# All v weight blocks staged ahead of the fifth frames, and the order of transposes around the second quarter changed

**Profile.** How to read it: one execution, slowest core, us unless ns; L and a number is a source line. 1 busy time by engine, 2 the same in 40 slices (tenths; PEclk the granted TensorE clock), 3 DMA queues, 4 the chain that set the end, 5 groups by cost and what they waited for, 6 DMA issues and landing times.

```text
span 278.8 us, 4648 instructions; the slowest of 8 cores (277.8 to 278.8 us)
## 1 busy us (share of the span) xinstructions
PE 257.1 (92%) x1768; PEld 141.1 (51%) x1768; DVE 179.4 (64%) x288; ACT 153.2 (55%) x271; POOL 59.1 (21%) x106
## 2 busy tenths in 40 slices
PE   4599979998999999999799899999999999999990
PEld 1486466655544554444466554545544544454440
DVE  1650443365499999999952595357573865657883
ACT  3355453987822398742199726825706543263374
POOL 1227461563400010006100002102202111121331
PEclk9999979999999999999999999999999999999998
DMA  6999999200699964428399039041426543536235
GB/s 174 309 317 357 324 313 359 71 1 2 104 142 177 212 104 112 78 76 174 97 159 179 12 52 315 11 153 75 152 75 228 161 156 138 167 153 209 95 150 226
DMA packets 23096, 44.37 MB, mean 159 GB/s; under 512 B 9665, under 2 KB 13377, under 8 KB 22946
## 3 DMA queue, kind: packets, MB, share of 16 engines
q1 hardware_dynamic: 21298, 38.90, 45.4%
q0 software_dynamic: 1488, 4.85, 11.3%
q10 hardware_dynamic: 288, 0.33, 0.3%
HBM read 38.00 MB, written 10.93 MB: 175 GB/s over the span
## 4 chain that ended last, share of the span: by engine, by line
PE 74%; ACT 11%; DVE 5%; DMA 5%; issue 2%; SPq 1%; POOL 1%; ACTq 0%; DVEq 0%
PE PS L377 69%; ACT WT L359 5%; DMA STG<-w_in 5%; PE PS L381 4%; DVE PL L373 3%; ACT HT L359 1%; SPq L356 1%; ACT HG L428 1%; ACT LNOT L359 1%; ACT SGP L359 1%; DVE PA L362 1%; DVE HG L373 1%; DVE XR L362 1%; POOL STAT L362 0%; ACT JUNKB L428 0%
## 5 line engine op out<-in xcount | busy, mean ns | idle before, releaser
L377 PE MATMUL PS<-HT,WIN 128*128 128x512 bf16 (+1 forms) x832 | 149.7, 338 | 5.0 <-ACT HT L359 3.7
L377 PEld LDWEIGHTS PS<-HT,WIN 128*128 128x128 bf16 x832 | 73.4, 103 | 69.7 <-ACT HT L359 3.6
L359 ACT ACTIVATE WT<-WTAB,PP 128x384 bf16<-128x384 f32 x64 | 33.6, 609 | 4.1 <-DMA WTAB<-wtab 4.1
L428 ACT ACTIVATE JUNKB<-XR 128x1024 bf16<-128x1024 f32 x12 | 12.7, 1057 | 41.7 <-DVE XR L362 41.7
L366 POOL TENSOR_SCALAR STAT<-STAT 128x1 f32<-128x1 f32 (+2 forms) x34 | 12.9, 380 | 106.2 <-ACT JUNKB L428 68.6
L362 DVE TENSOR_TENSOR XR<-PS,XR 128x512 f32<-128x512 f32 x32 | 22.0, 687 | 18.7 <-PE PS L377 18.6
L377 PE MATMUL PS<-WOUT,PL 128*128 128x512 bf16 x128 | 32.9, 379 | 0.0
L377 PE MATMUL PS<-WOUT,MIXC 128*128 128x512 bf16 x128 | 32.9, 379 | 0.0
L373 DVE SCALAR_TENSOR_TENSOR HG<-XA,STAT,GB 128x1024 bf16<-128x1024 f32 x16 | 21.2, 1326 | 17.5 <-POOL STAT L362 13.3
L359 ACT ACTIVATE HT<-PS 128x1024 bf16<-128x1024 bf16 x16 | 16.3, 1022 | 13.0 <-PE PS L381 13.0
L362 POOL TENSOR_TENSOR STAT<-STAT,NEGH 128x1 f32<-128x1 f32 (+2 forms) x34 | 19.9, 586 | 2.8
(11 more groups left out here) (107 smaller groups left out, 273.2 us busy)
## 6 DMA issues: line engine op xcount, KB each, us to landing
XA<-xp SPq DMA_DIRECT2D x16, 512.0 KB, 16.0
XR<-xp SPq DMA_DIRECT2D x16, 512.0 KB, 3.8
STG<-w_in SPq DMA_DIRECT2D x12, 512.0 KB, 16.5
yp<-XR SPq DMA_DIRECT2D x12, 512.0 KB, 2.6
vdram<-VST SPq DMA_DIRECT2D x4, 520.0 KB, 4.2
VS<-vdram SPq DMA_DIRECT2D x4, 520.0 KB, 6.7
WIN<-w_in POOLq DMA_DIRECT2D x2, 1024.0 KB, 16.2
WOUT<-w_out POOLq DMA_DIRECT2D x1, 2048.0 KB, 19.8
```

The lines of the kernel that those rows point to most:

```text
L359: S.op('act', lambda e: e.activation(out=out, in_=in_, func=func, **kw), reads=reads, writes=writes)
L377: S.op('pe', lambda e: e.matmul(out, lhsT=lhsT, rhs=rhs, start=start, stop=stop), reads=reads, writes=writes)
L428: S.op('act', lambda e: e.activation(out=junk, in_=xt, func=AF.Square, scale=1.0 / 32.0, accum_out=ss[0:npart, :]), reads=[xk, 'STAT'], wr ...
```

**Timings so far.**

| what | value |
|---|---|
| time, median of 3 | 279.7 us (279.62 to 279.82) |
| the profiled execution, its own time | 279.82 us |
| its span (slowest core; all cores 277.8 to 278.8) | 278.8 us |
| TensorE (PE) busy | 257.1 us, 92% |
| VectorE (DVE) busy | 179.4 us, 64% |
| ScalarE (ACT) busy | 153.2 us, 55% |
| GpSimd (POOL) busy | 59.1 us, 21% |
| TensorE's share of the chain that ended last | 74% |

**Task.**

```python
def mixer_layer(x, ...):
    h = rms_norm(x, norm_g)
    proj = h @ w_in                                   # (B, T, 2560)
    u, g_pool, v_a, v_b, g_conv = split(proj, 512 each)
    pooled = multiscale_pool(concat(pool_hist, u)) @ pool_mix * pool_scale
    pool_out = silu(g_pool) * pooled
    v = v_a * sigmoid(v_b)                            # GLU
    c = causal_dwconv(concat(conv_hist, v), dw_w, dw_b)
    c = silu(layer_norm(c)) @ pw_w + pw_b
    conv_out = silu(g_conv) * c
    return x + concat(pool_out, conv_out) @ w_out     # then a final rms_norm
```

**Modification.** All eight v weight blocks are now staged before tile 4's load, and cast in one row on GpSimd. The fourth v unit of quarter 0 moves up from behind the first two u tiles of quarter 1, and tile 4's transposes are put between its v_b and its v_a matmuls. From there each tile's transposes are called one tile ahead of the u matmuls, tile 8's ahead of the last u tile. Tile 11's transposes come ahead of the matmuls of `v_h`, the v of tile 'h'.

```diff
-        def v_unit(q, c):
+        def v_unit(q, c, between=None):
             acc, bk = proj(q, MVB + c)
+            if between is not None:
+                between()
             t = cnt['th'] % 2
...
-        for m in (0, 4, 1, 5, 2, 6):
+        for m in (0, 4, 1, 5, 2, 6, 3, 7):
             stage_win(m, 'sp')
         load_x(4)
         load_x(5)
-        stage_win(3, 'sp')
-        stage_win(7, 'sp')
         load_x(6)
         load_x(7)
...
-        for m in (0, 4, 1, 5, 2, 6):
+        for m in (0, 4, 1, 5, 2, 6, 3, 7):
             cast_win(m, 'pool')
         v_unit(0, 0)
         v_unit(0, 1)
         pre(4)
+        v_unit(0, 2)
         pre(5)
-        cast_win(3, 'pool')
-        cast_win(7, 'pool')
-        v_unit(0, 2)
-        trans(4)
-        trans(5)
+        v_unit(0, 3, lambda: trans(4))
         pre(6)
         utile, uout = u_tiles(1)
+        trans(5)
+        pre(7)
         utile(0)
-        utile(1)
-        pre(7)
-        v_unit(0, 3)
         for p in range(12, 14):
             load_x(p)
         trans(6)
+        utile(1)
         pre(8)
         trans(7)
+        utile(2)
         pre(9)
...
         cache_in()
-        utile(2)
+        trans(8)
         utile(3)
         pre('h')
         uout()
-        trans(8)
         pre(10)
         v_unit(1, 0)
         trans(9)
...
         trans(10)
+        trans(11)
         v_h()
-        trans(11)
         pre(13)
```

**Forecast.** TensorE's matmuls were taken to bound the kernel nearly everywhere; 5.4 us of standing or slow clock would become 3.2 us, a gain of 2.2 us, giving 277.5 us, range 276.2 to 279.6 us.

**Effect.** Change in run time: -0.29%.

The changed kernel takes 278.87 us (median of 20 runs, 278.24 to 281.4) against 279.74 us for the kernel before in the same series. The ratio is 0.9971 with a 95% interval of 0.9957 to 0.9985, so the kernel is faster by 0.8 us (0.4 to 1.2 us). A second series, timed later, gave 279.02 us and a ratio of 0.9986 (0.9967 to 1.0005). The profiled execution took 278.66 us, and its cores span 275.2 to 277.6 us; before, they spanned 277.8 to 278.8 us.

The account below looks back on a forecast made before the run.

Parts of the forecast that it names:

- 5.4 us of lost time to take away: Third v unit to u of quarter 2: TensorE waits 2.0, 0.6 and 1.1 us, plus 1.7 us for lower clock.
- Tile 4 lands later and is waited for by 1.2 us: Fourth v unit: tile 4 lands some 3 us later, ready at about 37.7 us; TensorE stands 1.2 us from 36.5 us.
- New waits of 1.0 us for tile 6 and 1.0 us for the u copies: Tile 6's frames come 1.0 us late on ScalarE; the next v unit waits 1.0 us for a bank.
- 1.1 us for tile 11's copy is covered: At `v_h`: its matmuls cover TensorE's 1.1 us wait for tile 11's copy.
- All of the saving reaches the end: Downstream of these matmuls, VectorE pooling included: all work starts from them, so the 2.2 us should reach the end.
- The clock: Around tile 4's wait: the granted clock holds over the shorter gap; before, mean 0.88 over 14 us cost about 1.7 us.

Follow-up runs that it names:

- the old order of loads: Changed kernel with v blocks 3 and 7 loaded behind tile 5 and cast behind tile 5's statistics: 281.33 us, ratio 1.0046.
- the last hunk alone: Kernel before with only tile 11's transposes moved ahead of the v of tile 'h': 278.54 us, ratio 0.9948.

**Why the prediction was right in direction and wrong in size.**

The prediction was 277.5 us (276.2 to 279.6), a gain of 2.2 us. Measured were 278.87 us and a gain of 0.8 us.

**Main cause.** The gain that was measured is that of one hunk, tile 11's transposes ahead of the v of tile 'h': alone it took the kernel to 278.54 us (ratio 0.9948), while all the rest without it took 279.41 us (ratio 0.9988, not told apart from 1). On an undisturbed core the hunk takes away 0.93 us of waiting for tile 11's copy and 0.31 us in which the weight loads of `v_h` stood for the copy of tile 'h'. The rest trades waits for waits: the matmuls stood 2.44 us before and 2.44 us after, up to the first v unit of quarter 1.

**The step that failed: 5.4 us of lost time to take away.** In the prediction's sum half of the 2.2 us came from tile 11's copy (1.1 us) and half from what lies ahead of it (4.3 us taken away, 3.2 us of new waits). The first half came, and the second did not: without the hunk the stretch from the first tanh to the u of quarter 2 became 0.2 us shorter. The prediction took 2.0 us of waiting for tile 5 and 1.7 us for a lower clock from the profile of the slowest core, core 6. Both belong to that core in that execution. On the other seven cores the wait was 1.2 us and the granted clock stayed at 1.00. Core 6 had begun about a microsecond ahead of them and met the load of tile 4's frames, so its longer wait gave back only that lead. The seven ended at 277.8 to 278.1 us and core 6 at 278.8 us, so all that core 6 lost beyond the others was worth 0.7 us of that execution's span, not the 2.5 us (0.8 of waiting and 1.7 of clock) that stood in the sum. With the sizes of a usual core, 1.2 + 0.6 + 1.1 us, the sum is 2.9 us, and another 0.7 us before the last u tiles, which the prediction left out.

**Tile 4 lands later and is waited for by 1.2 us.** It lands later, but by an uneven amount (its squares began at 32.0 to 35.6 us, against 31.1 to 31.8 us before), and no core waited for it in the first profile. The first tanh came at 26.9 to 29.0 us there, against 26.35 us on the core that was read, which gave the load time. On a core that starts early the wait exists: with the cache's doubling called later, one core with its first tanh at 26.63 us stood 1.35 us for tile 4. So too much was taken away and too much put back. With the usual core's 2.9 us taken away and its own 3.2 us put back, the prediction would have forecast a loss: that its direction came out right is in part luck.

**New waits of 1.0 us for tile 6 and 1.0 us for the u copies.** Right: 1.2 and 0.84 us on an undisturbed core. A wait of 0.41 us for tile 8 was not foreseen. The reason for the first was right too: with tile 6's squares called ahead of the fourth v unit, it vanished on all cores.

**1.1 us for tile 11's copy is covered.** Right: 0.2 us of waiting for the tile's scaling is left on an undisturbed core.

**All of the saving reaches the end.** On a usual core it does: from the first tanh to the u of quarter 2 core 1 took 35.14 us instead of 36.57 us, and from there to the end the cores take 213.4 to 214.1 us before and 213.0 to 213.9 us after. But the time is that of the slowest core, and it fell by 0.8 us only. One limit that stands close behind is GpSimd's wait for the load of the conv cache ahead of the statistics of tiles 10 and 11. In the two profiles of the change it landed at 51.0 to 55.3 us; with the old order of loads it was issued some 3 us later and landed at 54.7 to 57.8 us. In the first profile of the change this limit was met on one core, by 0.84 us for tile 11. In the second series of the change the core with the latest landing, 55.25 us, stood 1.37 and 1.24 us for those tiles and was the slowest at 277.9 us, while others ended at 275.5 us. With the cache's doubling called behind tile 12's statistics the changed kernel took 277.93 us (ratio 0.9933). Moving tile 6's squares forward gained nothing by itself (280.01 us), and with the doubling out of the way the two came to 276.77 us (ratio 0.9898). So on the cores where the load lands late, gain was lost to a wait that the kernel before hid in its own slack: in its profile no core waited for the scaling of tile 10 or 11.

**The clock.** In the first profile of the change cores 4 to 7 were granted 0.81 to 0.93 between 32 and 38 us, and their stretch was 0.9 us longer than on cores 1 to 3. It was no single case: over all 20 runs of that series these four cores had a mean clock of 0.990 against 0.996 on the others. In the second series both groups had 0.995, and the profile showed 1.00 on all cores in that stretch, so the order of work alone does not bring it. How much it took from the first series is open: the second, without it, was no faster (279.02 us).
What stays open: the last hunk alone and the whole change were not timed in one series, and their intervals overlap. That the whole is worse than its hunk is likely from the ratios, and not shown. How the gap between 1.4 us on an undisturbed core and 0.8 us in the time divides between the lower clock and the late load is not shown either.

**What to carry to other kernels.**

Before a wait is priced from the page of the slowest core, look at the same wait on the other cores: a stall or a lower clock that only one core has is worth at most the distance to the next slowest core (here 0.7 us), not its own length (2.5 us). When work on the critical engine is moved forward, follow every engine's queue in order behind it, and ask which loads stand in it: one instruction that waits for a late load holds everything called after it, and whether that matters depends on slack that the change is about to use up. One moved line can be worth a whole change, so split a change before it is judged.

**What the runs showed of the hardware.**

GpSimd's small operations stretched when VectorE's scaling was under way: on one core of the changed kernel the power operation on 128 values took 0.57 us by itself and 1.43 us where it began at 57.76 us, 0.28 us after the start of a VectorE scaling of 1.28 us. The Trainium skill, page "SBUF — State Buffer", section "Who interferes with whom", says that a VectorE instruction with two SBUF inputs and a GpSimd instruction that reads SBUF shut each other out, the second waiting for the first; the trace agrees, since the operation ended 0.43 us after VectorE was done. On that core it added about 0.9 us to the statistics of each of the tiles 10 and 11.

The landing of one 192 KB load behind the first burst scatters widely from core to core: 51.8 to 55.3 us in one execution of the changed kernel. Two of these cores issued it at the same time, 45.88 and 45.90 us, and could use it at 55.25 and 51.92 us.

Waits of one length were followed by a lower clock on some cores and not on others. With the old order of loads all eight cores stood 2.06 us for a cast; on four of them the granted clock then went to 0.50 (1.2 GHz), on the other four it stayed at 1.00. With tile 6's squares ahead, it went to 0.50 on four cores, on one of them with waits of 0.95 and 1.25 us and on another, for 6 us, with waits of 1.41 and 1.25 us. Waits of 1.37 and 1.24 us in the same place left a core of the whole change at 1.00.
